# A decoder layer on one core: six projection blocks inside attention, three more behind it

### What is the reference?

```python
xn = rmsnorm(x, norm_attn)
mq, mk, mv, mo, mi, mf, aq, ak, av, ga, gb = split(xn @ w_in)
h, C, n, m = mlstm_chunked(hq, hk, hv, i_log, logf, C0, n0, m0)
branch_a = sigmoid(mo) * norm(h)
branch_b = sliding_window_attention(aq, ak, av, sinks)      # prompt: window 128; sampled rows: cache + own rows
merged = sigmoid(ga) * branch_a + sigmoid(gb) * branch_b
x = x + merged @ w_out
x = x + square(relu(rmsnorm(x, norm_mlp) @ w_up)) @ w_down
```

### Which lines change?

`FILL_ATT` takes the units of blocks 15 to 20 in place of 15 to 23, over the same slots with the same weights, and the blocks behind attention are 21 to 25 in place of 24 and 25. All five engine programs read these two names, so the order changes on all of them. The blocks that move are 21 (`ga`) and 22, 23 (`gb`).

```diff
@@ -232,7 +232,7 @@
     p, x = divmod(s, NT)
     return p * PAIRS + sum(len(pairs_in(y)) for y in range(x))
 HALF = 2 * NB
-FILL_ATT = spread(units_of(15, 23), W_P0 + W_SS + W_P1)
+FILL_ATT = spread(units_of(15, 20), W_P0 + W_SS + W_P1)
 FILL_P0, FILL_SS, FILL_P1 = FILL_ATT[:HALF + 1], FILL_ATT[HALF + 1:-HALF - 1], FILL_ATT[-HALF - 1:]
 ATT_FIRST = FIRST_UNIT[15]
 ATT_UNITS = [sum(len(x) for x in y) for y in (FILL_P0, FILL_SS, FILL_P1)]
@@ -565,7 +565,7 @@
 
         S_PER = NT
         AQ_BLOCKS = (12, 14)
-        GB_BLOCKS = (24, 25)
+        GB_BLOCKS = (21, 25)
 
         def out_ring(m):
 
```

### What does the profiler show before the change?

One profiled execution on the slowest core, in us unless ns is written; L12 is line 12 of the kernel. 1 busy time (PEld: TensorE's weight loads), 2 busy tenths in 40 slices (PEclk: granted clock), 3 DMA queues, 4 the chain that ended last, 5 costly groups with the idle time before them and its releaser, 6 DMA issues.

```text
span 1660.2 us, 26819 instructions
## 1 busy us (share of the span) xinstructions
PE 1638.1 (99%) x10049; PEld 1495.6 (90%) x10049; DVE 949.5 (57%) x1753; ACT 633.9 (38%) x1407; POOL 350.8 (21%) x351
## 2 busy tenths in 40 slices
PE   9999999999999999999999999999999999999997
PEld 8999999899998899888988899999999999999996
DVE  5413323443145445763545877767777677766787
ACT  5523334332235433553403543333344443343332
POOL 3002001010001100111001233333333222223354
PEclk9999999999999999999999999999999999999999
DMA  7104354462311132211241101111111111110113
GB/s 220 53 28 136 64 71 100 51 89 28 69 30 26 36 80 49 52 26 26 64 147 38 52 26 50 51 51 51 51 43 33 51 51 51 51 41 35 51 64 114
DMA packets 138793, 99.46 MB, mean 60 GB/s; under 512 B 82376, under 2 KB 128464, under 8 KB 138712
## 3 DMA queue, kind: packets, MB, share of 16 engines
q1 hardware_dynamic: 138712, 98.34, 24.4%
HBM read 88.43 MB, written 11.60 MB: 60 GB/s over the span
## 4 chain that ended last, share of the span: by engine, by line
PE 96%; DVE 1%; DMA 1%; issue 1%; ACT 1%; POOL 0%; SPq 0%; DVEq 0%; POOLq 0%; ACTq 0%
PE bank L913 37%; PE bank L1285 23%; PE bank L1318 6%; PE bank L1319 6%; PE bank L1317 6%; PE bank L1265 5%; PE bank L858 3%; PE bank L1326 2%; PE bank L1099 2%; PE bank L1069 1%; PE bank L970 1%; PE bank L978 1%; PE bank L973 1%; PE bank L1016 1%; DMA xin<-in_x_prompt 1%
## 5 line engine op out<-in xcount | busy, mean ns | idle before, releaser
L1285 PE MATMUL bank<-xT_hi,w_hi 128*128 128x384 f32 (+1 forms) x768 | 250.7, 326 | 1.0 <-DVE xT_lo L1886 1.0
L1285 PE MATMUL bank<-xT_hi,w_lo 128*128 128x384 f32 (+1 forms) x768 | 250.6, 326 | 0.0
L1285 PE MATMUL bank<-xT_lo,w_hi 128*128 128x384 f32 (+1 forms) x768 | 250.5, 326 | 0.0
L913 PE MATMUL bank<-xT_hi,w_hi 128*128 128x384 f32 (+1 forms) x1008 | 194.1, 334 | 0.0
L913 PE MATMUL bank<-xT_hi,w_lo 128*128 128x384 f32 (+1 forms) x1008 | 186.2, 326 | 0.0
L913 PE MATMUL bank<-xT_lo,w_hi 128*128 128x384 f32 (+1 forms) x1008 | 186.1, 326 | 0.0
L913 PEld LDWEIGHTS bank<-xT_hi,w_hi 128*128 128x128 f32 x1008 | 166.5, 188 | 4.3 <-issue 2.9
L2589 POOL TENSOR_TENSOR e<-gain_b,e 128x512 f32<-128x512 f32 x60 | 78.2, 1304 | 434.9 <-ACT gain_b L1815 434.9
L913 PEld LDWEIGHTS bank<-xT_lo,w_hi 128*128 128x128 f32 x1008 | 168.7, 188 | 0.0
L913 PEld LDWEIGHTS bank<-xT_hi,w_lo 128*128 128x128 f32 x1008 | 168.7, 188 | 0.0
L2369 DVE TENSOR_TENSOR x<-bank,x 128x512 f32<-128x512 f32 x210 | 142.1, 691 | 31.5 <-PE bank L1319 30.9
(11 more groups left out here) (275 smaller groups left out, 3010.2 us busy)
## 6 DMA issues: line engine op xcount, KB each, us to landing
raw<-in_w_in SPq DMA_DIRECT2D x64, 256.0 KB, 4.5
raw<-in_w_up SPq DMA_DIRECT2D x16, 1024.0 KB, 5.3
raw<-in_w_down SPq DMA_DIRECT2D x16, 1024.0 KB, 5.0
raw<-in_w_in SPq DMA_DIRECT2D x9, 1024.0 KB, 5.4
xin<-in_x_prompt SPq DMA_DIRECT2D x8, 512.0 KB, 5.2
bc<-gate_rows SPq DMA_DIRECT2D x32, 128.0 KB, 6.9
Cin<-in_state_C SPq DMA_DIRECT2D x4, 1024.0 KB, 8.1
out<-Cin SPq DMA_DIRECT2D x16, 256.0 KB, 8.6
```

Source lines behind the costliest of these rows:

```text
L913: last = nc.tensor.matmul(out, lhsT, rhs, start=(step == 0), stop=(step == 3 * KT - 1))
L1285: last = nc.tensor.matmul(bank[unit_bank(g, u)][:, 0:cn], w[:, 0, k * WCOLS + tile * P:k * WCOLS + (tile + 1) * P], x[:, k, c0:c0 + cn], s ...
```

### How long did it take before?

| what | before |
|---|---|
| median of 3 runs | 1663.19 us |
| span of the profiled execution | 1660.2 us |
| PE busy | 1638.1 us (99%) |
| DVE busy | 949.5 us (57%) |
| ACT busy | 633.9 us (38%) |
| POOL busy | 350.8 us (21%) |
| chain that ended last: share of PE | 96% |
| of it, line 913 (units of the projection) | 37% |
| of it, lines 1069 and 1099 (attention scores and values) | 1% and 2% |
| granted PE clock, mean | 0.998 |

### Did it help?

Slower: a run takes 1.4% more time than it did.

The changed kernel takes 1686.14 us (median of 4 runs, 1682.99 to 1689.31) against 1662.82 us before (1662.0 to 1665.21). The ratio is 1.0136, 95% interval 1.0118 to 1.0153: slower. The intervals overlap.

What follows compares the result with a forecast made beforehand. TensorE, busy 99% of the span, was taken to bound the kernel. Losses of 5, 4.6 and 7.6 us, together 17, were discounted to 13, giving 1676 us, range 1666 to 1684.

Steps and rivals of the forecast that it cites:

- Direction and mechanism: In attention: slower, chance 0.87; empty slots lose the cover of the attention chain, and TensorE has hardly any gaps to gain.
- The last slot of each prompt section, 4.6 us: Empty last slot of both prompt sections: values wait for the copy and both selects, 2.3 us, twice.
- Slots between, 5 us: Inside the prompt sections: one unit in place of two leaves nearly no slack, 0.5 us for each of ten slots.
- The sampled section, 7.6 us: Empty slots of the sampled section expose copies before values, gathers before outputs and the first chain: sum 7.6 us.
- 0.7 us for each empty slot ahead of the values: Sampled section: an empty slot before the values exposes the two copies, 0.7 us, three times.
- 1.3 us ahead of the outputs: Sampled section: an empty slot before the outputs exposes the gather, 1.3 us, twice.
- 2.9 us for the first chain of the section: Sampled section, slot 1: empty, it exposes the whole first chain from scores to division, 2.9 us.
- Together 17 us; I discount it to 13: All three attention sections: waits of 17 us, cut to 13 since stalls overlap and late units lend slack: 1676 us.
- The other side, 1658 us: Fewer unit-attention changes and a longer three-bank stretch spare 0.3 us a change, 5 us less; chance of faster 0.05.

### Why was the prediction wrong in its size, and what the slowdown is?

**The main cause.** The change moves 18 projection units out of attention, so that six of the 17 slots in each of its three sections stand empty, and TensorE waits there for the chain of ScalarE, VectorE and GpSimd. TensorE's waits in attention went from 1.6 to 15.8 us: 14.2 of the 23.2 us by which this stretch of the trace grew. The rest is its clock: in the sampled section the granted clock was 0.93 in place of 1.00, behind some of the waits it was 0.50, and the same work took 9.1 us longer in this trace and 6.0 us in a second one of the changed kernel. Filling the waits with small products that nothing reads made the changed kernel 5.0 us faster (1682.89 to 1677.85 us) and brought the clock of the sampled section back to 1.00, though the time until attention's chain was ready stayed. So that run shows that the clock is a part of its own; its size varies from run to run. In the first trace a further 2.6 us lay ahead of attention, where nothing was changed; the second lacks them, and their cause is open.

**Direction and mechanism: right.** The prediction was 1676 us, slower, because a unit in a slot covers attention's chain and nothing is gained behind it. The moved units take 3.95 us each behind attention, with no wait. Thinning the sampled section alone cost 16.0 us (2.7 us of them ahead of attention in its trace) and the prompt sections alone 7.6 us, together the whole loss.

**The last slot of each prompt section, 4.6 us: right as a wait.** The wait for the copy and both selects was foreseen from the times of the kernel before. It measured 4.5 us over the two sections, of which 0.2 us were there before. That the values behind it could themselves run slowly (2.98 and 3.61 us in place of 1.94 in one trace, in another not) was not foreseen.

**Slots between, 5 us: too much.** The prediction took 0.5 us for each of ten empty slots inside the prompt sections. In the changed kernel they cost 1.1 us in four waits; in the middle of a section the transposes followed the single unit at once. It is not that one unit is always enough: with the same 36 units dealt so that nearly every pair of half blocks had exactly one, and with fewer empty slots in the sampled section, the kernel took 1673.09 us and these waits were 8.0 us in twelve places. A lone unit of 384 columns was then mostly followed by no wait, one of 320 columns always by one, 0.3 us as a rule.

**The sampled section, 7.6 us: near in its waits, short in all.** The waits there grew by 8.8 us, from 1.4 to 10.2, and the section lost 14.2 us; the rest is the clock. The prediction took 0.7 us for each empty slot ahead of the values and 1.3 us ahead of the outputs, from one place each, and 2.9 us for the first chain of the section. Measured were 1.6, 0.7 and 1.1 us, 1.2 and 2.8 us, and 2.3 us. The larger ones are where ScalarE or VectorE had first to split weights of the next block (1.6 and 2.8 us) or to read a unit out of its bank (1.1 us). Each goes through its instructions in the order of its program, and in a second trace of the changed kernel a split of 1.05 us on ScalarE (582.58 to 583.63) stands directly ahead of the copies that end the 1.6 us wait. Ahead of the 2.8 us gather stand a split on ScalarE and then one of 1.22 us on VectorE. The price of an empty slot is not one number; it depends on what these two engines have in their order just there.

**The step that failed: "Together 17 us; I discount it to 13".** The undiscounted sum of the waits was 17.2 us and the measured one 14.2, so a small discount was in place for the waits: 13 us were forecast and 14.2 measured. But the sum had no term for the clock; it put it at nothing without saying so. The prediction reckoned every matmul at the time that it had in the kernel before, where TensorE hardly ever waits and the granted clock is 0.998. With the clock's 5 to 9 us beside 14 us of waits one comes to 1682 to 1686 us, near what the two comparisons measured (1682.89 and 1686.14). Such a term couldn't be read from the kernel before, but its kind could have been named and the range drawn further up. It ended at 1684: the first comparison lies above it, the second within it, so what differs from execution to execution, the clock and the 2.6 us ahead of attention, decides on which side of that bound a time falls.

The Trainium skill, "TensorE: Matmul & The Clock Gate", Part 1, describes that clock as having two levels, 1.2 and 2.4 GHz, and as varying between runs of one kernel in which matmuls it catches at the lower one. The traces agree with both. Behind the 2.3 us wait the granted clock went from 1.00 to 0.50 and back to 1.00, and a pass of 320 columns took 1.44 or up to 2.47 us. Of the four places behind waits of 2.3, 1.6, 1.2 and 2.8 us the first three had slow passes in one execution of the changed kernel and the last had not; in another the place behind the 1.2 us wait had none and the one behind 2.8 us had (a pass of 2.81 us). With the sampled section alone thinned the first two had none and the last two had (behind 1.6 and 2.8 us).

**The other side, 1658 us: did not come.** Fewer changes between units and attention, and three banks in place of two, were to spare 5 us, at 0.3 us a change that was read from no row. Behind attention a unit costs 3.95 us, as much as the mean of the units within it (4.17 with 384 columns, about 3.5 with 320).

### What carries over to other kernels?

Filler work in a dependent chain is worth what it covers where it stands, not what it amounts to: before you thin it out, walk through each slot and write down the chain that is left bare, with what the other engines have to do first in their own order. Then add the clock of TensorE: a kernel without waits has it for free, and one with a few waits of 1 to 3 us can lose it, for the work behind the wait. Here it did so in the sampled section in each of the three traces that have such waits there unfilled (granted clock 0.93 or 0.94), while waits in the prompt sections alone, twelve of up to 1.5 us in one run and two of 2.2 us in another, left the mean of the run at 0.998. If filler has to be thinned, take it where the trace shows slack, and leave the last slot ahead of a hand-over and the sections with the shortest work of their own filled.

### What was not expected of the hardware?

- Waits as short as 1.2 us were followed by passes at a lower clock (2.63 us in place of 1.66 for eight matmuls of 384 columns). A wait of 2.8 us was once followed by none, and waits of 2.2 us ahead of the last values of a prompt section by slow matmuls in one trace of the changed kernel and by none in another. The same kernel's executions go with this: 1682.99 us at a mean clock of 0.994 and 1689.31 us at 0.991.
- Work whose result nothing reads, put into the waits, made the kernel faster by 5.0 us. Twice as much of it cost 11.6 us against the same kernel with half of it (1689.45 and 1677.85 us, on two chips whose kernel before took 1662.14 and 1662.21).
- A float32 product of the 128x128 identity left two records and about 0.24 us (19 in 4.51 us), while four transposes of the same size, one record each, hold 0.44 us in the chain of waits, 0.11 us each.
